# First channel block's products moved into the first stage of an encoder kernel, and its transposes set inside the products

## The chip, the core and the metric

The kernel runs on one core of a Trainium2 chip. The metric is device time in microseconds of one execution, median over runs; lower is better. The engines have short names here: PE is the matrix engine (TensorE; PEld is its loading of weights), DVE is VectorE, ACT is ScalarE, POOL is GpSimd, and SP is the engine whose queue issues all DMAs of the stages spoken of here.

## What is computed

A one-layer encoder over 512 + 1024 rows of 1024 channels and 16 meta rows. Cut to what matters here, the reference does:

```python
h = layer_norm(jnp.concatenate([meta, x], axis=1), ln_in_g, ln_in_b)
proj = x @ lp['w_in']                       # x is h here; 2432 columns
y_rwkv = rwkv7_bidir(proj[..., :RWKV_IN_WIDTH], ...)   # the first 1664 columns
y_attn = axial_gqa(proj[..., RWKV_IN_WIDTH:Q_END], ...) # the last 768: q, k, v
```

Then follow the output projection, a layer norm, a feed-forward block and a second layer norm. The output must be close to float32, so the kernel splits every operand of a large product into a rounded part (`_hi`) and what the rounding left off (`_lo`) and adds three products: hi·hi, hi·lo and lo·hi.

## The kernel before, in words

The kernel is a row of stages, each a block of five instruction streams (SP, POOL, ACT, DVE, PE) that wait for each other through semaphores alone. Between two stages stand a barrier of all engines, a clearing of the old stage's semaphores by POOL, and a second barrier (`clear`, L102). The change touches the first two stages.

**`front`, the first stage.** It walks over 13 tiles of 128 rows (12 of x, one with the meta rows). For tile t: SP loads x; DVE measures it (`stat`, L322 to L328), POOL takes the root (`root`, L229), DVE makes the shift (`centre`, L333), ACT normalises into `hn` (L275), DVE multiplies by the gain (`scale`, L341), POOL adds the bias (`shift`, L235) and counts `hn_done`. PE transposes `hn` in 8 squares into the bank set `tp` (`turn`, L428). ACT rounds that into `h_hi` (`round_off`, L284), DVE subtracts the rest into `h_lo` (`rest`, L351) and counts `lo_done`. Both stay in SBUF for the next stage. PE multiplies the tile with the 768 q, k, v columns (`product`, L442: 48 matmuls, 8 values of k times three parts times widths 512 and 256), where tile t waits for `lo_done` of its own tile and for `qk_done` of tile t-2, which tells that the result bank has been read. ACT squares the result (L291, L292) and copies v (L294), DVE sums (`sums`, L361 and L363), POOL takes the root (`qk_root`, L239), DVE scales the heads (`norm_heads`, L371 to L379, ends with `qk_done`), POOL multiplies by the sine (`swap`, L251, two instructions) and DVE adds (`rotate`, L385 and L389). SP stores the row tile (L215). Each engine's stream has a fixed order: in step t DVE does sums(t-2), stat(t+2), scale(t+1), rest(t), norm_heads(t-2), centre(t+2), rotate(t-2); POOL does qk_root(t-2), shift(t+1), root(t+2), swap(t-2); PE does turn(t), product(t-1).

**`columns`, the second stage.** It makes the other 1664 columns in 13 channel blocks of 128, transposed (channels on partitions). Block m needs its weights loaded (`load`, L527), rounded by ACT (`split`, L605) and subtracted by POOL (`split`, L580, counts `lo_done`). PE then does four groups of 24 matmuls of 388 columns (`group`, L723), one per bank of `mm`, and ACT copies each out of its bank (`evict`, L612). PE starts with a wait for three constants (`const_loaded`, the DMAs of L521 to L523), and so does DVE (L653, first instruction L657). Two blocks' weights fit in memory; block m+2 is loaded when block m has been subtracted.

The functions in full, with the line numbers of the profile:

Of the kernel before, what the change touches and what calls it, by code (L numbers as in the profile page):

```python
# [111 lines left out]
def front(nc, d, hT):  # L112
# [5 lines left out]
    with ExitStack() as ctx:  # L118
        sb, ps, sem = alloc(ctx, nc)
        ident = sb("fr_ident", [P, P])  # L120
        ln_g = sb("fr_ln_g", [P, D])
        ln_b = sb("fr_ln_b", [P, D])
        neg_half = sb("fr_neg_half", [P, 10])
        x_in = sb("fr_x", [P, 2, D])
        hn = sb("fr_hn", [P, 2, D])
# [16 lines left out]
        tp = ps("fr_tp", [P, 4, 512])  # L142
        mm = ps("fr_mm", [P, 2, 2, 512])
# [28 lines left out]
        vec = sem("fr_vec")  # L172

# [8 lines left out]
        with nc.Block() as block:  # L182
            @block.sync
            def _(sp):
# [22 lines left out]
                def step(t):  # L207
# [15 lines left out]
            def _(pool):  # L223
# [7 lines left out]
                def shift(t):  # L231
# [3 lines left out]
                    nc.gpsimd.tensor_tensor(hn[:, t % 2, :], hn[:, t % 2, :], ln_b[:, :], ALU.add).then_inc(hn_done, 1)  # L235

# [17 lines left out]
                def step(t):  # L254
# [14 lines left out]
            def _(act):  # L269
# [26 lines left out]
                def step(t):  # L296
# [122 lines left out]
            def _(pe):  # L419
# [12 lines left out]
                def product(t):  # L432
# [4 lines left out]
                    for k in range(KT):  # L437
                        if t == 0:
# [7 lines left out]
                def step(t):  # L446
                    if is_tile(t):
                        turn(t)
# [3 lines left out]
                slots(step)  # L452


def columns(nc, d, hT):
# [12 lines left out]
    with ExitStack() as ctx:  # L468
# [6 lines left out]
        w_in = sb("co_w", [P, 2, KT, P])  # L475
        w_hi = sb("co_w_hi", [P, 2, KT, P], F32R)
        w_lo = sb("co_w_lo", [P, 2, KT, P], F32R)
# [9 lines left out]
        mm = ps("co_mm", [P, 4, 512])  # L487
        tp = ps("co_tp", [P, 4, 512])
        const_loaded = sem("co_const")
        consts_made = sem("co_consts_made")  # L490
        w_loaded = [sem("co_w0"), sem("co_w1")]
        hi_done = sem("co_hi_done")
        lo_done = sem("co_lo_done")
        group_done = sem("co_group_done")
# [23 lines left out]
        with nc.Block() as block:  # L518
            @block.sync
            def _(sp):  # L520
# [24 lines left out]
                load(0)  # L545
                load(1)
# [23 lines left out]
            def _(pool):  # L570
# [22 lines left out]
                split(0)  # L593
                for i in range(MB):
                    if i + 1 < MB:
                        split(i + 1)
# [4 lines left out]
            def _(act):  # L601
# [31 lines left out]
                split(0)  # L633
                split(1)
# [2231 lines left out]
```

## Time and profile before

| | us |
|---|---|
| median of 3 runs | 2804.73 (2800.19 to 2805.98) |
| the profiled execution, its own time | 2802.56 |
| its span, first to last instruction | 2800.5 |
| PE busy in the span | 2566.7 (92%) |
| DVE busy | 1407.1 (50%) |
| POOL busy | 992.6 (35%) |
| ACT busy | 806.0 (29%) |
| mean granted clock of PE | 0.953 of full |

The first stage takes the first 174 us, the second stage reaches to about 440 us. In the page's view of the span in 40 equal slices (70 us each) PE reads 9 tenths nearly everywhere; the third slice, 140 to 210 us, where the two stages meet, reads 6. Times in the timeline are from the start of the span; a row gives start, duration, engine, line, operation, tiles, the count of merged instructions and in brackets how long the engine idled before and who ended that.

### The profile page before, as it was taken

The page shows a single profiled execution, that of the slowest core. Times are in us where ns is not written, and L with a number is a line of the kernel's source. Part 1 is how long each engine was busy: PE and PEld are TensorE (multiplying, and loading weights), DVE is VectorE, ACT ScalarE, POOL GpSimd, SP SyncE. Part 2 cuts the span into 40 slices and gives each one's busy share as a digit, 9 for nine tenths or more (in the row PEclk, how much of TensorE's full clock was granted, in tenths as well). Part 3 has the DMA queues.
Part 4 walks back from the last instruction along what each step waited for, and adds up shares of the span by engine and source line. Part 5 has one row for each costly group of instructions (what it writes and reads, how often), then busy time and mean ns, then how long its engine had stood idle before and what let it go on. Part 6 is the DMA issues. An engine that isn't in the chain of part 4 may idle for free. (4 is left out here: it accounts for less than half of the span.)

```text
span 2800.5 us, 56079 instructions
## 1 busy us (share of the span) xinstructions
PE 2566.7 (92%) x23399; PEld 2244.7 (80%) x23399; DVE 1407.1 (50%) x2263; ACT 806.0 (29%) x1438; POOL 992.6 (35%) x603
## 2 busy tenths in 40 slices
PE   6969994999968999999958979999999989999996
PEld 5759993555537999999946769999999989999995
DVE  7834544565546776666648942323223453232235
ACT  3311312444333444444431122121121322111211
POOL 4731622466651222222127833322223243222231
PEclk9989996899987999999969989999999999999998
DMA  5312322000012222222133412222222132222211
GB/s 183 130 50 77 100 75 73 16 23 8 8 45 56 84 84 68 62 61 61 34 113 114 133 54 83 66 55 74 60 60 72 48 106 60 60 66 68 60 30 45
DMA packets 207354, 190.89 MB, mean 68 GB/s; under 512 B 16598, under 2 KB 174294, under 8 KB 207162
## 3 DMA queue, kind: packets, MB, share of 16 engines
q1 hardware_dynamic: 207162, 188.09, 22.3%
q8 instruction: 150, 2.46, 0.4%
q14 instruction: 42, 0.34, 0.0%
HBM read 147.16 MB, written 40.89 MB: 67 GB/s over the span
## 5 line engine op out<-in xcount | busy, mean ns | idle before, releaser
L2422 POOL TENSOR_TENSOR ff_w_lo<-w_raw,ff_w_hi 128x1024 fp32r<-128x1024 f32 x132 | 320.6, 2451 | 717.9 <-ACT ff_w_hi L2477 526.2
L2693 PE MATMUL ff_gu<-ff_x_hi,ff_w_hi 128*128 128x384 f32 x1408 | 472.0, 335 | 6.9 <-DVE ff_x_lo L2566 6.9
L2693 PE MATMUL ff_gu<-ff_x_lo,ff_w_hi 128*128 128x384 f32 x1408 | 471.5, 335 | 0.0
L2693 PE MATMUL ff_gu<-ff_x_hi,ff_w_lo 128*128 128x384 f32 x1408 | 471.4, 335 | 0.0
L2575 DVE SCALAR_TENSOR_TENSOR ff_th<-ff_th,ff_gu 128x384 f32<-128x384 f32 x88 | 48.8, 555 | 554.4 <-ACT ff_th L2489 554.4
L2693 PEld LDWEIGHTS ff_gu<-ff_x_hi,ff_w_hi 128*128 128x128 f32 x1408 | 265.1, 188 | 8.2 <-DVE ff_x_lo L2566 7.4
L2693 PEld LDWEIGHTS ff_gu<-ff_x_hi,ff_w_lo 128*128 128x128 f32 x1408 | 265.2, 188 | 0.8
L2693 PEld LDWEIGHTS ff_gu<-ff_x_lo,ff_w_hi 128*128 128x128 f32 x1408 | 265.1, 188 | 0.0
L2588 DVE TENSOR_TENSOR x<-ff_dn,x 128x512 f32<-128x512 f32 x264 | 179.0, 689 | 120.3 <-PE ff_dn L2704 120.0
L2704 PE MATMUL ff_dn<-ff_w_hi,ff_a_hi 128*128 128x512 f32 x528 | 207.3, 393 | 7.1 <-DVE x L2588 7.0
L2704 PE MATMUL ff_dn<-ff_w_hi,ff_a_lo 128*128 128x512 f32 x528 | 207.1, 392 | 0.0
L2704 PE MATMUL ff_dn<-ff_w_lo,ff_a_hi 128*128 128x512 f32 x528 | 207.0, 392 | 0.0
L911 POOL TENSOR_TENSOR at_acc<-at_prob,at_acc 128x512 f32<-128x512 f32 x129 | 165.1, 1279 | 79.0 <-ACT at_prob L970 70.3
L1037 DVE TENSOR_REDUCE at_top<-at_S 128x1 f32<-128x348 f32 (+1 forms) x256 | 122.9, 491 | 137.5 <-PE at_S L1143 137.4
L1532 POOL TENSOR_TENSOR sc_H<-sc_H,sc_WC 128x512 f32<-128x512 f32 x44 | 61.0, 1385 | 348.7 <-DVE sc_H L1717 348.7
L2489 ACT ACTIVATE ff_th<-ff_gu 128x384 f32<-128x384 f32 x88 | 43.3, 493 | 490.0 <-PE ff_gu L2693 490.0
L723 PE MATMUL co_mm<-h_hi,co_w_hi 128*128 128x388 f32 x416 | 143.0, 344 | 25.3 <-POOL co_w_lo L580 25.3
L723 PE MATMUL co_mm<-h_hi,co_w_lo 128*128 128x388 f32 x416 | 142.1, 342 | 0.0
L723 PE MATMUL co_mm<-h_lo,co_w_hi 128*128 128x388 f32 x416 | 141.2, 339 | 0.0
L970 ACT ACTIVATE at_prob<-at_ST 128x512 f32<-128x512 f32 x160 | 92.6, 595 | 126.9 <-PE at_ST L1166 125.9
L2704 PEld LDWEIGHTS ff_dn<-ff_w_hi,ff_a_hi 128*128 128x128 f32 x528 | 100.0, 189 | 28.8 <-issue 8.2
L1811 PE MATMUL sc_lb<-sc_X,sc_G 64*64 64x64 f32 x3200 | 115.2, 222 | 2.1 <-DVE sc_X L1707 2.1
(272 smaller groups left out, 5242.5 us busy)
## 6 DMA issues: line engine op xcount, KB each, us to landing
w_raw<-in_w_ffn_in SPq DMA_DIRECT2D x88, 512.0 KB, 5.0
w_raw<-in_w_ffn_out SPq DMA_DIRECT2D x44, 512.0 KB, 3.7
sc_x<-scratch_chT SPq DMA_DIRECT2D x72, 256.0 KB, 3.2
fr_x<-in_x SPq DMA_DIRECT2D x13, 512.0 KB, 5.0
co_w<-in_w_in SPq DMA_DIRECT2D x13, 512.0 KB, 5.7
scratch_chT<-co_sh SPq DMA_DIRECT2D x8, 785.0 KB, 4.3
scratch_scan<-sc_out SPq DMA_DIRECT2D x24, 260.0 KB, 2.6
mo_sc<-scratch_scan SPq DMA_DIRECT2D x24, 260.0 KB, 3.0
```

Of the source, the lines that this page charges most:

```text
L723: last = nc.tensor.matmul(mm[:, g, 0:WIDTH], w[:, m % 2, k, :], x[:, k, g * WIDTH:(g + 1) * WIDTH], start=(j == 0), stop=(j == len(parts) ...
L911: nc.gpsimd.tensor_tensor(acc[:, u % 2, h, :], prob[:, h, (tile0(u) + i - 1) % ROOM, :], prob_meta[:, u % 2, h, :] if i == 1 else acc[:, u ...
L970: nc.scalar.activation(prob[:, h, n % ROOM, :], ST[:, h, :], ACT.Exp, scale=SCALE).then_inc(exp_done, 1)
L1037: nc.vector.tensor_reduce(top[:, s % 2, c // len(starts), c % len(starts):c % len(starts) + 1], S[:, n % 2, 0:unit_keys(s)[2]], AX.X, ALU. ...
L1532: nc.gpsimd.tensor_tensor(H[:, s], H[:, s], w, ALU.mult).then_inc(h_ok[s], 1)
L1811: last = nc.tensor.matmul(lb[half(c), s, half(h)], G[half(c), un.ring, c, h, half(c)], X[half(c), s, half(h)], start=True, stop=True)
L2422: nc.gpsimd.tensor_tensor(w_lo[:, q, x, :], w[:, q, x, :], w_hi[:, q, x, :].bitcast(F32), ALU.subtract).then_inc(done, 1)
L2489: nc.scalar.activation(th[:, :], gu[:, g, 0, 0:GRP], ACT.Tanh, scale=0.5).then_inc(th_done, 1)
L2575: v = step.inc(nc.vector.scalar_tensor_tensor(out=th[:, :], in0=th[:, :], scalar=1.0, in1=gu[:, g, 0, 0:GRP], op0=ALU.add, op1=ALU.mult))
L2588: nc.vector.tensor_tensor(y[:, t, c], dn[:, n % 4, :], y[:, t, c], ALU.add).then_inc(y_added, 1)
L2693: last = nc.tensor.matmul(gu[:, g, m, 0:GRP], ww[:, q, m, k * P:(k + 1) * P], xx[:, k, g * GRP:(g + 1) * GRP], start=(j == 0), stop=(j == ...
L2704: last = nc.tensor.matmul(dn[:, n % 4, :], aa[:, q, t * P:(t + 1) * P], ww[:, q, 2, c], start=(j == 0), stop=(j == len(parts) - 1))
```

## The change

Three things change together.

1. The two bank sets of PSUM and the five semaphores that count the channel blocks' weights are made in `build` and shared by both stages. The weight buffers `co_w`, `co_w_hi`, `co_w_lo` (two blocks each) are laid over the memory of `fr_x`, `fr_hn` and `fr_ln_g` with `fr_ln_b`, which have the same sizes.
2. In the first stage SP loads the weights of channel blocks 0 and 1 behind the store of row tile 9, once the last tile is normalised. ACT rounds block 0 behind squares(11) and block 1 behind squares(12); POOL subtracts block 0 behind swap(11) and block 1 behind swap(12). PE does the four groups of block 0 behind the last row tile's product. The second stage begins at block 1; its ACT copies block 0's groups out at once.
3. In PE's stream of the first stage, turn(t+1) stands inside product(t), behind k = 1, and no longer ahead of it.

Taking scratch memory in a helper scope puts a barrier of all engines ahead of the first stage, and the shared semaphores add one clearing and one barrier behind the second stage.

```diff
-def front(nc, d, hT):
+def front(nc, d, hT, banks, edge, blocks, signals):
...
+        x_in, hn, ln_g, ln_b = edge
+        co_in, co_hi, co_lo = blocks
...
-        tp = ps("fr_tp", [P, 4, 512])
-        mm = ps("fr_mm", [P, 2, 2, 512])
+        tp, mm = banks[0], banks[1][:, :, :].rearrange("p (q c) n -> p q c n", q=2)
...
                     if is_tile(t + 3) and t >= 0:
                         load(t + 3)
+                    if t == LAST:
+                        sp.wait_ge(normed, LAST + 1)
+                        for m in range(2):
+                            sp.dma_start(co_in[:, m, :, :], d["w_in"].rearrange("(k p) n -> p k n", p=P)[:, :, m * P:(m + 1) * P]).then_inc(co_loaded[m], 16)
                     if is_tile(t - 2):
...
+                def rest_of(m):
+                    pool.wait_ge(hn_done, LAST + 1)
+                    pool.wait_ge(co_hi_done, m + 1)
+                    nc.gpsimd.tensor_tensor(co_lo[:, m, :, :], co_in[:, m, :, :], co_hi[:, m, :, :].bitcast(F32), ALU.subtract).then_inc(co_lo_done, 1)
...
                     if is_tile(t - 2):
                         swap(t - 2)
+                    if t > LAST:
+                        rest_of(t - LAST - 1)
...
+                def round_block(m):
+                    act.wait_ge(tp_done, 2 * (LAST + 1))
+                    for q in range(2):
+                        act.wait_ge(h_stored[q], 16 * (NT // 2))
+                    act.wait_ge(co_loaded[m], 16)
+                    nc.scalar.activation(co_hi[:, m, :, :], co_in[:, m, :, :], ACT.Copy).then_inc(co_hi_done, 1)
...
+                    if t > LAST:
+                        round_block(t - LAST - 1)
...
                     for k in range(KT):
+                        if k == KT // 4 and is_tile(t + 1):
+                            turn(t + 1)
                         if t == 0:
                             pe.wait_ge(w_lo_done, k + 1)
...
                 def step(t):
-                    if is_tile(t):
-                        turn(t)
+                    if t == 0:
+                        turn(0)
                     if is_tile(t - 1):
                         product(t - 1)
 
                 slots(step)
-
-
-def columns(nc, d, hT):
+                pe.wait_ge(co_hi_done, 1)
+                pe.wait_ge(co_lo_done, 1)
+                for g in range(4):
+                    channel_group(pe, nc, tp, blocks, hT, co_group_done, 0, g)
+
+
+def channel_group(pe, nc, mm, blocks, hT, group_done, m, g):
+
+    h_hi, h_lo = hT
+    _, w_hi, w_lo = blocks
+    width = (T_REAL + N_META) // 4
+    parts = [(w, x, k) for k in range(KT) for w, x in ((w_hi, h_hi), (w_lo, h_hi), (w_hi, h_lo))]
+    for j, (w, x, k) in enumerate(parts):
+        last = nc.tensor.matmul(mm[:, g, 0:width], w[:, m % 2, k, :], x[:, k, g * width:(g + 1) * width],
+                                start=(j == 0), stop=(j == len(parts) - 1))
+    last.then_inc(group_done, 1)
+
+
+def columns(nc, d, hT, banks, blocks, signals):
...
-                load(0)
-                load(1)
                 for i in range(MB):
...
-                split(0)
                 for i in range(MB):
-                    if i + 1 < MB:
+                    if 1 < i + 1 < MB:
                         split(i + 1)
...
-                split(0)
-                split(1)
                 for i in range(MB):
                     if 0 < i < MB - 1:
                         split(i + 1)
...
-                for i in range(MB):
+                for i in range(1, MB):
                     pe.wait_ge(lo_done, i + 1)
                     pe.wait_ge(hi_done, i + 1)
                     group(i, 0)
...
-        front(nc, d, (h_hi, h_lo))
+        sb, ps, sem = alloc(keep, nc)
+        banks = (ps("fc_a", [P, 4, 512]), ps("fc_b", [P, 4, 512]))
+        signals = ([sem("co_w0"), sem("co_w1")], sem("co_hi_done"), sem("co_lo_done"), sem("co_group_done"))
+        with ExitStack() as first:
+            rows = alloc(first, nc)[0]
+            edge = (rows("fr_x", [P, 2, D]), rows("fr_hn", [P, 2, D]), rows("fr_ln_g", [P, D]), rows("fr_ln_b", [P, D]))
+        blocks = (sb("co_w", [P, 2, KT, P]), sb("co_w_hi", [P, 2, KT, P], F32R), sb("co_w_lo", [P, 2, KT, P], F32R))
+        front(nc, d, (h_hi, h_lo), banks, edge, blocks, signals)
```

PE where product(0) ends and product(1) begins, before (`fr_tp` and `fr_mm` are the two bank sets; in brackets the semaphores waited for):

```order
L442 MATMUL fr_mm<-fr_w_hi,h_lo 128x512
L442 MATMUL fr_mm<-fr_w_hi,h_lo 128x256
L428 MATMUL fr_tp<-fr_ident,fr_hn 128x128 [waits fr_lo_done,fr_hn_done]
L428 MATMUL fr_tp<-fr_ident,fr_hn 128x128 x7
L442 MATMUL fr_mm<-fr_w_hi,h_hi 128x512 [waits fr_lo_done]
L442 MATMUL fr_mm<-fr_w_hi,h_hi 128x256
```

The eight transposes of tile 2 stand between the two products and the wait for `fr_hn_done` with them. The same eight now, inside product(1) (the bank sets are called `fc_a` and `fc_b`):

```order
L462 MATMUL fc_b<-fr_w_hi,h_lo 128x512
L462 MATMUL fc_b<-fr_w_hi,h_lo 128x256
L446 MATMUL fc_a<-fr_ident,fr_hn 128x128 [waits fr_lo_done,fr_hn_done]
L446 MATMUL fc_a<-fr_ident,fr_hn 128x128 x7
L462 MATMUL fc_b<-fr_w_hi,h_hi 128x512
L462 MATMUL fc_b<-fr_w_hi,h_hi 128x256
```

They look alike, but now these are the rows behind k = 1 of product(1), whose first row, twelve matmuls earlier, holds the wait for `fr_lo_done`.

POOL at the end of the first stage, before, from qk_root(11) to the second stage's first subtract (behind a stage's end a semaphore is reused, and the list names it by its first owner):

```order
L239 TENSOR_TENSOR fr_qk_rstd<-fr_ssq,fr_neg_half 128x10 [waits fr_ssq_done]
L251 TENSOR_TENSOR fr_turned<-fr_qk,fr_sin 128x20x16 [waits fr_out_done,fr_qk_done]
L251 TENSOR_TENSOR fr_turned<-fr_qk,fr_sin 128x20x16
L239 TENSOR_TENSOR fr_qk_rstd<-fr_ssq,fr_neg_half 128x10 [waits fr_ssq_done]
L251 TENSOR_TENSOR fr_turned<-fr_qk,fr_sin 128x20x16 [waits fr_out_done,fr_qk_done]
L251 TENSOR_TENSOR fr_turned<-fr_qk,fr_sin 128x20x16
L182 UNCONDITIONAL_BRANCH
L104 ISA [waits barrier_Pool_Activation_PE_DVE_SP_gather]
L569 UNCONDITIONAL_BRANCH [waits barrier_Pool_Activation_PE_DVE_SP_gather]
```

The two subtracts of the channel blocks' weights come behind the branch into the second stage. The same place now:

```order
L246 TENSOR_TENSOR fr_qk_rstd<-fr_ssq,fr_neg_half 128x10 [waits fr_ssq_done]
L258 TENSOR_TENSOR fr_turned<-fr_qk,fr_sin 128x20x16 [waits fr_out_done,fr_qk_done]
L258 TENSOR_TENSOR fr_turned<-fr_qk,fr_sin 128x20x16
L242 TENSOR_TENSOR co_w_lo<-co_w,co_w_hi 128x1024 [waits co_hi_done,fr_hn_done]
L246 TENSOR_TENSOR fr_qk_rstd<-fr_ssq,fr_neg_half 128x10 [waits fr_ssq_done]
L258 TENSOR_TENSOR fr_turned<-fr_qk,fr_sin 128x20x16 [waits fr_out_done,fr_qk_done]
L258 TENSOR_TENSOR fr_turned<-fr_qk,fr_sin 128x20x16
L242 TENSOR_TENSOR co_w_lo<-co_w,co_w_hi 128x1024 [waits co_hi_done,fr_hn_done]
L180 UNCONDITIONAL_BRANCH
L104 ISA [waits barrier_Pool_Activation_PE_DVE_SP_gather]
L597 UNCONDITIONAL_BRANCH [waits barrier_Pool_Activation_PE_DVE_SP_gather]
```

Each subtract stands behind a swap, the first one ahead of qk_root(12).

PE where the stages meet, before:

```order
L442 MATMUL fr_mm<-fr_w_hi,h_lo 128x512
L442 MATMUL fr_mm<-fr_w_hi,h_lo 128x256
L182 UNCONDITIONAL_BRANCH
L715 UNCONDITIONAL_BRANCH [waits barrier_Pool_Activation_PE_DVE_SP_release]
L723 MATMUL co_mm<-h_hi,co_w_hi 128x388 [waits fr_qk_const,fr_w0,fr_half_made]
```

And now, the last of block 0's 96 matmuls and block 1's first:

```order
L486 MATMUL fc_a<-h_hi,co_w_lo 128x388
L486 MATMUL fc_a<-h_lo,co_w_hi 128x388
L180 UNCONDITIONAL_BRANCH
L740 UNCONDITIONAL_BRANCH [waits barrier_Pool_Activation_PE_DVE_SP_release]
L486 MATMUL fc_a<-h_hi,co_w_hi 128x388 [waits co_hi_done,fr_x1,co_lo_done,fr_half_made]
```

Block 0's four groups moved ahead of the branch; the first matmul behind it is block 1's and still waits for the constants (`fr_half_made` is the reused `const_loaded`).

## Rows read from the trace of the kernel before

**Rows 1.** Timeline where the stages meet: start us, duration us, engine, line [idle before].

```profile
170.36 0.32 SPq L215 DMA_DIRECT2D scratch_qkv<-fr_out  x1
173.77 0.33 SPq L521 DMA_DIRECT2D co_ident<-in_ident  x1
...
179.42 0.17 DVE L657 TENSOR_SCALAR co_keep<-co_mu 128x13 f32<-128x13 f32 x1 [9.09 <-DMA co_k_k<-in_k_k]
...
182.40 4.67 POOL L580 TENSOR_TENSOR co_w_lo<-co_w,co_w_hi 128x1024 fp32r<-128x1024 f32 x2 [8.21 <-ACT co_w_hi L605]
...
184.84 0.66 PE L723 MATMUL co_mm<-h_hi,co_w_hi 128*128 128x388 f32 x1 [25.34 <-POOL co_w_lo L580]
```

**Rows 2.** DMA issues from 169 to 200 us: KB each, us from issue to landing.

```profile
co_w<-in_w_in SPq DMA_DIRECT2D x3, 512.0 KB, 6.1
scratch_qkv<-fr_out SPq DMA_DIRECT2D x1, 384.0 KB, 2.3
co_k_k<-in_k_k SPq DMA_DIRECT2D x1, 256.0 KB, 4.8
```

**Rows 3.** DMA issues of a later stage, 1451 to 1452.3 us, the same columns.

```profile
mo_gn_g<-in_gn_g SPq DMA_DIRECT2D x1, 256.0 KB, 3.6
```

**Rows 4.** ACT's timeline: copying out the fourth group of blocks 0 and 1.

```profile
204.66 0.63 ACT L612 ACTIVATE co_raw<-co_mm 128x372 f32<-128x372 f32 x3 [3.75 <-PE co_mm L723]
...
221.54 0.63 ACT L612 ACTIVATE co_raw<-co_mm 128x372 f32<-128x372 f32 x3 [3.75 <-PE co_mm L723]
```

**Rows 5.** Stretches: length, busy PE, PEld, DVE, ACT, POOL, PE's granted clock, DMA.

```profile
159.00:160.00 1.00, 0.50 (x4) 0.18 (x2) 0.70 (x1) 0.46 (x1) 1.00 (x1) 1.00 0.00 0
...
163.00:164.00 1.00, 0.00 (x0) 0.00 (x0) 0.11 (x1) 0.00 (x0) 0.81 (x1) 0.53 0.95 387
...
190.00:191.00 1.00, 1.00 (x7) 1.00 (x6) 0.00 (x0) 0.00 (x0) 0.00 (x0) 0.82 0.00 0
```

**Rows 6.** POOL's timeline at the end of the first stage: swap(11), qk_root(12).

```profile
158.92 2.33 POOL L251 TENSOR_TENSOR fr_turned<-fr_qk,fr_sin 128x320 f32<-128x320 f32 x2 [1.93 <-DVE fr_qk L379]
163.19 1.96 POOL L239 TENSOR_TENSOR fr_qk_rstd<-fr_ssq,fr_neg_half 128x10 f32<-128x10 f32 x1 [1.94 <-DVE fr_ssq L363]
```

**Rows 7.** Timeline of the same stretch, DVE: the last instruction of rotate(11).

```profile
161.35 0.82 DVE L389 TENSOR_TENSOR fr_out<-fr_out,fr_turned 128x640 f32<-128x640 f32 x1 [1.65 <-POOL fr_turned L251]
```

**Rows 8.** PE's timeline over one row tile in mid-stage.

```profile
100.00 1.09 PE L428 MATMUL fr_tp<-fr_ident,fr_hn 128*128 128x128 f32 x8 [1.02 <-POOL fr_hn L235]
100.84 0.59 PE L442 MATMUL fr_mm<-fr_w_hi,h_hi 128*128 128x512 f32 x2
...
110.44 0.77 PE L428 MATMUL fr_tp<-fr_ident,fr_hn 128*128 128x128 f32 x5 [1.02 <-POOL fr_hn L235]
```

**Rows 9.** POOL's timeline over the same row tile: shift, then swap.

```profile
97.55 2.39 POOL L235 TENSOR_TENSOR fr_hn<-fr_hn,fr_ln_b 128x1024 f32<-128x1024 f32 x1 [0.85 <-DVE fr_hn L341]
...
100.87 2.36 POOL L251 TENSOR_TENSOR fr_turned<-fr_qk,fr_sin 128x320 f32<-128x320 f32 x2
```

**Rows 10.** DVE's timeline over it: rest, the end of norm_heads, the end of rotate.

```profile
97.39 1.28 DVE L351 TENSOR_TENSOR h_lo<-fr_tp,h_hi 128x512 fp32r<-128x512 f32 x2
...
100.41 0.28 DVE L379 TENSOR_TENSOR fr_qk<-fr_qk,fr_gain 128x128 f32<-128x128 f32 x1
...
103.33 0.82 DVE L389 TENSOR_TENSOR fr_out<-fr_out,fr_turned 128x640 f32<-128x640 f32 x1 [0.84 <-POOL fr_turned L251]
```

**Rows 11.** DVE's timeline: sums(1), where DVE waits for PE's product by way of ACT.

```profile
51.81 0.82 DVE L361 TENSOR_REDUCE fr_ssq<-fr_square 128x10 f32<-128x640 f32 x1 [1.18 <-ACT fr_square L292]
```

**Rows 12.** DVE's timeline, early: two subtracts, the second under POOL's L235.

```profile
17.51 0.95 DVE L345 TENSOR_TENSOR fr_w_lo<-fr_out,fr_w_hi 128x768 fp32r<-128x768 f32 x1
18.38 3.10 DVE L345 TENSOR_TENSOR fr_w_lo<-fr_w,fr_w_hi 128x768 fp32r<-128x768 f32 x1
```

**Rows 13.** POOL's timeline, early: the first instruction of the stage, and that L235.

```profile
0.75 0.11 POOL L224 MEMSET fr_neg_half<- 128x10 f32 x1 [0.29 <-POOLq L2860]
...
17.67 2.99 POOL L235 TENSOR_TENSOR fr_hn<-fr_hn,fr_ln_b 128x1024 f32<-128x1024 f32 x1 [4.59 <-DVE fr_hn L341]
```

More of the change, by code:

```diff
@@ L120, in front @@
         ident = sb("fr_ident", [P, P])
-        ln_g = sb("fr_ln_g", [P, D])
-        ln_b = sb("fr_ln_b", [P, D])
+        x_in, hn, ln_g, ln_b = edge
+        co_in, co_hi, co_lo = blocks
         neg_half = sb("fr_neg_half", [P, 10])
-        x_in = sb("fr_x", [P, 2, D])
-        hn = sb("fr_hn", [P, 2, D])
         stats = sb("fr_stats", [P, 2, 12])
@@ L172, in front @@
         vec = sem("fr_vec")
+        co_loaded, co_hi_done, co_lo_done, co_group_done = signals
         def is_tile(t):
@@ L474, in columns @@
         neg_half = sb("co_neg_half", [P, 2 * TILES])
-        w_in = sb("co_w", [P, 2, KT, P])
-        w_hi = sb("co_w_hi", [P, 2, KT, P], F32R)
-        w_lo = sb("co_w_lo", [P, 2, KT, P], F32R)
+        w_in, w_hi, w_lo = blocks
         raw = sb("co_raw", [P, 2, ST])
@@ L486, in columns @@
         lora = sb("co_lora", [P, ST])
-        mm = ps("co_mm", [P, 4, 512])
-        tp = ps("co_tp", [P, 4, 512])
+        mm, tp = banks
         const_loaded = sem("co_const")
         consts_made = sem("co_consts_made")
[L491 to L494, printed above, removed]
+        w_loaded, hi_done, lo_done, group_done = signals
         raw_done = sem("co_raw_done")
@@ L720, in group @@
                     wait(pe, raw_done, EVICTED[-1] * (m - 1) + EVICTED[g])
-                    parts = [(w, x, k) for k in range(KT) for w, x in ((w_hi, h_hi), (w_lo, h_hi), (w_hi, h_lo))]
-                    for j, (w, x, k) in enumerate(parts):
-                        last = nc.tensor.matmul(mm[:, g, 0:WIDTH], w[:, m % 2, k, :], x[:, k, g * WIDTH:(g + 1) * WIDTH],
-                                                start=(j == 0), stop=(j == len(parts) - 1))
-                    last.then_inc(group_done, 1)
+                    channel_group(pe, nc, mm, blocks, hT, group_done, m, g)
                 def turn(m):
@@ L2756, in build @@
         h_lo = keep.enter_context(nc.sbuf_tensor("h_lo", [P, KT, (NT + 1) * P], F32R))
-        front(nc, d, (h_hi, h_lo))
+        sb, ps, sem = alloc(keep, nc)
[6 more added lines that the diff above has]
+        front(nc, d, (h_hi, h_lo), banks, edge, blocks, signals)
         if upto >= 2:
-            columns(nc, d, (h_hi, h_lo))
+            columns(nc, d, (h_hi, h_lo), banks, blocks, signals)
     if upto >= 4:
```

## The prediction

> **What bounds the kernel now.** I read the stretches with PE's clock first, then the timeline where the first two stages meet, then one row tile of the first stage on PE, POOL and DVE, and last the DMA issues. Where the stages meet, PE stands still. Its last product of the first stage ends at 159.5 (the stretch from 159 to 160 is half busy [rows 5]), and its next matmul starts at 184.84, after 25.34 us of idle time that the subtract of block 0's weights ends [rows 1]. In the gap POOL and DVE finish the last row tiles, SP's last store is issued at 170.36 and lands 2.3 later, the next stage starts at 173.77, the constants are there at 179.42, and the weights are loaded, rounded and, at 182.40 + 4.67 / 2 = 184.74, subtracted [rows 1, 2]. Behind the gap the second stage is PE alone: block 1's fourth group follows block 0's by 221.54 - 204.66 = 16.88 us with no other wait [rows 4], so what moves block 1 moves the end of the stage and, as every later stage starts behind a barrier, the end of the kernel.
>
> In mid-stage the first stage is bound by DVE and POOL, not by PE. A row tile takes 110.44 - 100.00 = 10.44 us, of which PE waits 1.02 for POOL's shift [rows 8]. DVE hardly rests: it waits 0.84 for the swap, and POOL's shift waits 0.85 for DVE's scale [rows 9, 10]; scale, shift, root, swap, rotate, sums, scale is the ring that sets the period. PE's own work is 0.84 for the eight transposes and 110.44 - 1.02 - 100.84 = 8.58 for a product, 9.42 in all.
>
> **The transposes inside the products.** Nothing of PE's work is saved, only where it waits. Product(t) no longer stands behind turn(t+1), but it still waits for `qk_done` of tile t-2, which DVE gives at 100.41 + 0.28 = 100.69 [rows 10]; it started at 100.84 [rows 8]. So it starts 0.15 earlier, takes the eight transposes in after twelve of its matmuls, about 2.1 us (12/48 of 8.58), and ends at 100.69 + 9.42 = 110.1, 0.7 later than the 109.42 of before. Who waits for that: sums follows rotate in DVE's stream, at 103.33 + 10.44 + 0.82 = 114.6, so product and squares have 4 us of room. The transposes end near 100.69 + 2.1 + 0.8 = 103.6, and the next rest begins at 97.39 + 10.44 = 107.8 [rows 10]; the rounding between them has room too. In mid-stage the edit is worth nothing and costs nothing, since the ring does not pass through PE.
>
> It is worth something once, early. Sums(1) waits 1.18 us for product(1) [rows 11], which before stood behind the transposes of tile 2, whose bias add came late. Now product(1) can start when its own `rest` is done, so I take this wait as gone and the ring as 1.18 earlier from there on; the bound on the other side is 0.
>
> **Block 0's products in the first stage.** SP issues both loads behind the store of row tile 9, three tiles ahead of the end, some 25 us before the stage's last store. A weight load of this size took 6.1 [rows 2] and ACT's rounding stands behind squares(11), so block 0 is rounded well before POOL is free; only the two issues stand ahead of the stores of tiles 10 to 12, which wait for DVE anyway. POOL subtracts block 0 behind swap(11). That swap ended at 158.92 + 2.33 = 161.25 [rows 6]; it now ends 1.18 earlier, and 0.29 later for the barrier added at the program's start, bounded by the idle ahead of the stage's first instruction, which holds one barrier already [rows 13]. The subtract takes 4.67 / 2 = 2.34 [rows 1]. PE starts block 0 at 161.25 - 1.18 + 0.29 + 2.34 + 0.1 (the hop from 184.74 to 184.84) = 162.8.
>
> Here two engines meet that did not before: rotate(11) on DVE and the subtract on POOL both start when swap(11) ends (rotate 0.1 later [rows 6, 7]). Early in the stage a DVE subtract that takes 0.95 alone took 3.10 when it began under POOL's L235, and that L235 took 2.99, against 2.39 in mid-stage, when a DVE subtract had begun 0.16 before it [rows 9, 12, 13]. So the later one waits for the other. POOL is first here by 0.1, so I take 0 for its subtract; the other bound is 0.82, DVE's whole instruction. DVE's rotate then ends up to 2.34 late, qk_root(12) comes up to 3 us late, and the second subtract does the same to rotate(12). The stage's last store, which landed at 172.7, comes by 178 at the latest, still under PE's block 0. The Trainium skill, "SBUF — State Buffer", section "Who interferes with whom", says that a DVE instruction with two SBUF inputs and a GpSimd instruction that reads SBUF share a port pair which the first to issue holds to its end. The trace agrees (0.95 against 3.10), and by that rule POOL's price is 0 or DVE's 0.82, as bounded above.
>
> PE stands still from about 159 to 162.8. Its clock fell to half at 163.06 (the stretch from 163 to 164 has a mean of 0.53), 3.5 us after its last matmul [rows 5], so this pause of 3.3 to 3.8 us lies on the edge. I take it as fallen. Block 0 then costs what it cost before, 204.66 - 184.84 = 19.82 to its last copy-out [rows 1, 4]. Of this the slow start is 19.82 - 16.88 - 0.2 = 2.74: at 190.36, by the stretch's mean of 0.82, the clock is full again [rows 5]. The other bound is no fall, 2.74 less. PE ends block 0 at 162.8 + 19.8 = 182.6, and this now ends the stage.
>
> **The start of the second stage.** From the landing of the last store (170.36 + 2.3) to the stage's first DMA lay 1.1 us [rows 1, 2], so it starts at 183.7. The weights no longer matter; the constants do, for PE and DVE both wait for them: 179.42 - 173.77 = 5.65 [rows 1], hence 189.4. The load of `k_k` took 4.8 of this with two weight loads behind it; the like load of another stage took 3.6 [rows 2, 3], so 1.2 less is possible. In these 5.65 us ACT copies block 0's four groups out, which before lay beside block 1's products; block 2's load follows the constants at once and has all of block 1 to land. PE's clock has fallen in the pause of 6.8 us, so block 1 now bears the slow start that block 0 bore: its last copy-out comes at 189.4 + 19.8 = 209.2, where it came at 221.54. That is 12.3 earlier. One more clearing and barrier stand behind the stage; the 1.1 us between the stages hold two barriers and a clearing, so half of it, 0.55 (bounds 0 and 1.1). Net gain: 12.3 - 0.55 = 11.8 us.
>
> The profiled execution took 2802.56, 2.06 over its span of 2800.5 and 2.17 under the median of 2804.73. By its own time the changed kernel takes 2790.8; I give the median, 2804.73 - 11.8 = 2792.9.
>
> **The rivals.** (1) The clock stays full through the short pause, or the constants land faster: 2.74, 1.2, or both, and the small bounds, a gain of 14 to 16.5, 2788 to 2791. The pause is close to the 3.5 us that the clock held before, which speaks for it; that POOL's subtract cannot start before the swap's end speaks against it. (2) The weights come late: POOL reaches its subtract, which stands in order ahead of qk_root(12), and waits for ACT's copy. Each microsecond past 160.4 moves block 0 and the last row tile alike; the gain falls under 5.6 us, to 2800 or so, if the rounding ends past 166.6. Load and rounding have some 15 us for 6.1 and about 1, which speaks against it. (3) Slower: taking the transposes in the middle of an accumulation costs PE each time, when it leaves the product and when it returns. PE has 1.02 us of slack a tile; if the two turns cost over that, PE becomes the bound, and at 1.02 + 11.8 / 12 = 2.0 us a tile the gain is gone; at 2.6 us the kernel takes 2804.73 + 7 = 2812. Against it: before, the first matmul of a product started 0.84 after the first transpose [rows 8], so one turn costs nearly nothing where it shows.
>
> **How the numbers follow.** My forecast, a gain of 9.5 to 13, gets 0.62; rival 1 gets 0.22; rival 2, or another cause that eats half the gain, 0.1; rival 3 gets 0.04; 0.02 is left. The range runs from rival 1's 2788.5 to the forecast with its costs at the upper bounds (11.8 less 1.18, 0.82 and 0.55 is 9.2, or 2795.5) and some of the 5.8 us that the runs of one kernel spread over: 2788.5 to 2798. A change under 0.2% (5.6 us) is about what a measurement of this kernel can't tell from none. Faster 0.86, the same 0.10, slower 0.04.
>
> **What would show it.** After the change, PE's idle time ahead of block 0 is near 3.5 us and ended by POOL's subtract; the clock is half for the first 5 us of block 0 or not at all; sums(1) no longer waits; the row tiles keep 10.44 us; the constants, not the weights, end PE's wait of about 6.8 us ahead of block 1; block 1's last copy-out stands near 209. A row tile over 11 us, or a wait of ACT's rounding for its load, would prove me wrong.

## The result, and the profile after

The changed kernel takes 2788.7 us in the median of its runs (2778.3 to 2792.45), the kernel before, run beside it, 2804.43: a ratio of 0.994, 95% interval 0.9928 to 0.9952, or 13.5 to 20.2 us less. The forecast was 11.8. So the change helps as foretold, but the gain was put too small. The profiled execution took 2790.77 (span 2789.0), 11.8 under the profiled one of before; that this equals the forecast is chance, as shown below.

The timeline where the stages meet, of the changed kernel, answers to [rows 1, 6, 7] (start us, duration us, engine, line, idle before in brackets):

```profile
160.08 2.34 POOL L258 TENSOR_TENSOR fr_turned<-fr_qk,fr_sin 128x320 f32<-128x320 f32 x2 [1.93 <-DVE fr_qk L397]
162.38 2.34 POOL L242 TENSOR_TENSOR co_w_lo<-co_w,co_w_hi 128x1024 fp32r<-128x1024 f32 x1
...
162.52 2.88 DVE L407 TENSOR_TENSOR fr_out<-fr_out,fr_turned 128x640 f32<-128x640 f32 x1 [1.66 <-POOL fr_turned L258]
...
164.86 0.66 PE L486 MATMUL fc_a<-h_hi,co_w_hi 128*128 128x388 f32 x1 [3.38 <-POOL co_w_lo L242]
...
184.39 0.33 SPq L551 DMA_DIRECT2D co_ident<-in_ident  x1
...
189.22 0.69 PE L486 MATMUL fc_a<-h_hi,co_w_hi 128*128 128x388 f32 x1 [5.70 <-DMA co_k_k<-in_k_k]
```

The pause of 25.34 us is now two, 3.38 ended by POOL's subtract and 5.70 ended by the constant `k_k`. Between them block 0 takes 189.22 - 5.70 - 164.86 = 18.66.

ACT's timeline: block 0's four groups copied out at the stage's start, and block 1's fourth group, which stood at 221.54 [rows 4].

```profile
184.41 1.85 ACT L639 ACTIVATE co_raw<-fc_a 128x388 f32<-128x388 f32 x7 [21.01 <-PEq L105]
...
207.71 0.64 ACT L639 ACTIVATE co_raw<-fc_a 128x372 f32<-128x372 f32 x3 [3.68 <-PE fc_a L486]
```

Stretches of the changed kernel, columns as in [rows 5], the third number from the right being PE's granted clock:

```profile
163.00:164.00 1.00, 0.00 (x0) 0.00 (x0) 1.00 (x1) 0.40 (x1) 1.00 (x1) 1.00 0.00 0
164.00:165.00 1.00, 0.14 (x1) 0.17 (x2) 1.00 (x1) 0.00 (x0) 0.72 (x1) 0.90 0.00 0
165.00:168.00 3.00, 3.00 (x10) 3.00 (x11) 1.30 (x3) 0.00 (x0) 1.58 (x1) 0.50 0.33 131
169.00:183.00 14.00, 14.00 (x81) 14.00 (x80) 4.94 (x6) 0.00 (x0) 4.70 (x3) 1.00 0.07 28
190.00:192.00 2.00, 2.00 (x8) 2.00 (x8) 1.97 (x2) 1.06 (x1) 0.01 (x1) 0.50 0.07 16
```

The clock was full through the pause and fell as block 0 began; three to four us later it was full again. Block 1 began at half clock too. Before, block 0 had run at half clock for 190.36 - 184.84 = 5.5 us.

PE's timeline over a row tile in mid-stage, against [rows 8]; L446 are the transposes, L462 the product:

```profile
91.42 0.58 PE L462 MATMUL fc_b<-fr_w_hi,h_hi 128*128 128x512 f32 x2 [1.01 <-issue]
...
93.59 1.03 PE L446 MATMUL fc_a<-fr_ident,fr_hn 128*128 128x128 f32 x8
94.38 0.59 PE L462 MATMUL fc_b<-fr_w_hi,h_hi 128*128 128x512 f32 x2
...
101.87 0.58 PE L462 MATMUL fc_b<-fr_w_hi,h_hi 128*128 128x512 f32 x2 [0.89 <-issue]
```

The period is 10.45, as before. The eight transposes take 94.38 - 93.59 = 0.79 out of the product, no more than when they stood ahead of it, and PE's idle time has moved to the product's start.

### The profile page after: what moved, and what is told of

Its sections match the earlier page's. It is cut to its first block and busy times, and to the rows that moved or that the text cites. A ratio compares the mean times of both kernels' runs of the same rounds, so it can differ in the third digit from the quotient of the medians.

```text
span 2789.0 us, 56110 instructions
## 1 busy us (share of the span) xinstructions
PE 2570.4 (92%) x23399; PEld 2248.6 (81%) x23399; DVE 1412.1 (51%) x2263; ACT 808.3 (29%) x1438; POOL 993.7 (36%) x603
## 5 line engine op out<-in xcount | busy, mean ns | idle before, releaser
L486 PE MATMUL fc_a<-h_hi,co_w_hi 128*128 128x388 f32 x416 | 143.2, 344 | 9.1 <-DMA co_k_k<-in_k_k 5.7
L486 PE MATMUL fc_a<-h_hi,co_w_lo 128*128 128x388 f32 x416 | 141.6, 340 | 0.0
L486 PE MATMUL fc_a<-h_lo,co_w_hi 128*128 128x388 f32 x416 | 141.6, 340 | 0.0
```

Of the source, the lines that this page charges most:

```text
L486: last = nc.tensor.matmul(mm[:, g, 0:width], w[:, m % 2, k, :], x[:, k, g * width:(g + 1) * width], start=(j == 0), stop=(j == len(parts) ...
```

## The experiments

**Where the time was won.** Every later stage starts at a barrier, so each profile tells by its first DMAs how far a stage is ahead. First the changed kernel again.

> The changed kernel itself once more, for a second profile. In the first one the second stage ended 13.9 us earlier than before and the kernel 11.8 earlier, where the median of the runs is 15.7 earlier. Theory: up to the second stage's end nothing differs between runs, so that end stands within 0.5 us of 426.7 again, and what separates 11.8 from 15.7 lies behind it, in stages that the change does not touch, where the granted clock rises and falls at other places. Rival: the gain of the first two stages itself differs between runs (the pause ahead of block 0 falls under half clock or not), and the second stage's end moves by 1.5 to 3 us with it.

```diff
  (the changed kernel, nothing edited)
```

2787.79 against 2803.11 before, 0.9946 (0.993 to 0.9963). Rows of its timeline:

```profile
163.98 0.66 PE L486 MATMUL fc_a<-h_hi,co_w_hi 128*128 128x388 f32 x1 [3.33 <-POOL co_w_lo L242]
...
206.73 0.63 ACT L639 ACTIVATE co_raw<-fc_a 128x372 f32<-128x372 f32 x3 [3.68 <-PE fc_a L486]
...
426.71 0.34 SPq L896 DMA_DIRECT2D at_ident<-in_ident  x1
...
804.74 0.33 SPq L1457 DMA_DIRECT2D sc_ident<-in_ident  x1
```

The same rows of the changed kernel's first profile, the starts of the third and fourth stage, and under them those of the kernel before:

```profile
427.67 0.34 SPq L896 DMA_DIRECT2D at_ident<-in_ident  x1
...
805.73 0.33 SPq L1457 DMA_DIRECT2D sc_ident<-in_ident  x1
```

```profile
441.24 0.33 SPq L875 DMA_DIRECT2D at_ident<-in_ident  x1
...
820.30 0.33 SPq L1436 DMA_DIRECT2D sc_ident<-in_ident  x1
```

The lead is how much earlier than before a stage's first DMA stands. At the third stage it is 441.24 - 427.67 = 13.57 in the first profile and 14.53 in the second; at the fourth, 14.57 and 15.56; at the last, by the same DMA of each (1646.58 before, 1634.35 and 1630.84 after), 12.23 and 15.74. So the first two stages give 13.6 to 14.5, the third 1.0 more in both profiles, and the first profile lost 2.3 again in the fourth and fifth stages. The change touches none of these three later stages. The theory held but for its 0.5: the second stage's end moved by 0.96 us.

> The kernel before once more, for a second profile of it. In the first, block 0 took 19.82 us from its first matmul to its fourth copy-out and block 1's fourth copy-out stood at 221.54. Theory: the length of half clock at block 0's start differs between executions, so block 0 takes between 18.6 and 19.9 and that copy-out stands between 220 and 222; the first profile's 19.82 was one end of this. Rival: before, behind a pause of 25 us, it is 19.8 every time.

```diff
  (the kernel before, nothing edited)
```

2804.66 against 2805.07, 1.0002 (0.9991 to 1.0013). Its rows for block 0's first matmul and its fourth copy-out:

```profile
185.19 0.66 PE L723 MATMUL co_mm<-h_hi,co_w_hi 128*128 128x388 f32 x1 [25.30 <-POOL co_w_lo L580]
...
205.07 0.63 ACT L612 ACTIVATE co_raw<-co_mm 128x372 f32<-128x372 f32 x3 [3.75 <-PE co_mm L723]
```

Block 0 took 19.88 again: of the kernel before I had expected it shorter in some executions, and two profiles (with turns_alone, which keeps this part, three: 203.42 - 183.64 = 19.78) show none. Its last stage began at 1650.27, 3.7 later than in the first profile, from a third stage 0.4 later: stages four and five vary by themselves by 3 us.

**The parts apart.**

> The kernel before with only the transposes moved into the products. Theory, from the profile of the change (the wait of sums(1) went from 1.18 to 0.60 us, the period stayed 10.44): the first stage ends 0.6 earlier, less than the runs can tell, a ratio of 0.999 to 1.001. Rival of the prediction: the wait goes whole, 1.2 us. Rival on the other side: PE loses 0.9 us a tile where the product starts late for DVE, and 12 tiles give the first stage 2 us or more.

```diff
   for k in range(KT):
+      if k == KT // 4 and is_tile(t + 1):
+          turn(t + 1)
...
-  if is_tile(t):
-      turn(t)
+  if t == 0:
+      turn(0)
```

2799.23 against 2803.11, 0.9985 (0.9974 to 0.9996). DVE's sums(1), PE's clock while product(1) runs, and ACT's copy-out of block 1's fourth group:

```profile
50.53 0.81 DVE L361 TENSOR_REDUCE fr_ssq<-fr_square 128x10 f32<-128x640 f32 x1
...
42.50:45.00 2.50, 2.50 (x19) 2.25 (x18) 2.46 (x5) 1.09 (x2) 1.65 (x2) 1.00 0.55 208
...
220.30 0.63 ACT L614 ACTIVATE co_raw<-co_mm 128x372 f32<-128x372 f32 x3 [3.75 <-PE co_mm L725]
```

The rival, which is the prediction's own term, is right here: the wait of 1.18 is gone whole and block 1 is 1.24 earlier. In the changed kernel it was not gone; the same rows of its profile:

```profile
52.87 0.82 DVE L379 TENSOR_REDUCE fr_ssq<-fr_square 128x10 f32<-128x640 f32 x1 [0.58 <-ACT fr_square L308]
...
42.50:45.00 2.50, 2.50 (x11) 2.31 (x10) 2.33 (x7) 0.62 (x1) 1.97 (x1) 0.50 0.64 187
```

Product(1) ran at half clock to past 45 there, and from its first matmul to ACT's square of its result it took 12.1 us, in turns_alone 11.1. The transposes stand in the same place in both, so the half clock leaves the wait of 0.58. The other profiles with the transposes inside agree that the wait goes by the execution: there is none in warm, pool_first, consts_early, loads_behind_10 and all_three_again, and 0.54 to 0.74 in after_again, no_added_barriers, loads_behind_11 and all_three. So the first step of the sum turns on the clock too. The interval of the runs reaches from 1.1 to 7.3 us; what of it goes beyond 1.2 no row shows.

> The changed kernel with the transposes put back ahead of the products. Theory: nearly the whole gain, a ratio to the kernel before of 0.994 to 0.9955, the start of block 0 within 1 us of the changed kernel's 164.9. Rival: without the moved transposes product(12) ends 2 us earlier against POOL's subtract, PE's pause grows from 3.4 to 5.4 us, and block 0's slow start costs as much as before, 2.7 in place of 1.7 us: 1 us more.

```diff
-      if k == KT // 4 and is_tile(t + 1):
-          turn(t + 1)
...
-  if t == 0:
-      turn(0)
+  if is_tile(t):
+      turn(t)
```

2788.74 against 2803.11, 0.9945 (0.9923 to 0.9967): the whole gain, within what the runs can tell. PE's first matmul of block 0, PE's clock a few us later, ACT's fourth copy-out of block 1:

```profile
164.43 0.66 PE L484 MATMUL fc_a<-h_hi,co_w_hi 128*128 128x388 f32 x1 [3.88 <-POOL co_w_lo L242]
...
168.00:170.00 2.00, 2.00 (x8) 2.00 (x7) 1.93 (x5) 0.00 (x0) 0.13 (x1) 0.50 0.00 0
...
209.08 0.63 ACT L637 ACTIVATE co_raw<-fc_a 128x372 f32<-128x372 f32 x3 [3.68 <-PE fc_a L484]
```

The pause grew by 0.5, not by 2, so the rival's cause is out. Its price came all the same: block 0 was at half clock longer and took 19.81, and this profile is 1.4 to 2.4 behind the changed kernel's at the copy-out. A pause of 3.39 in consts_early, below, was followed by 19.82, so the half us more of pause need not be the reason.

> The changed kernel without the barrier that it adds at the program's start and without the clearing and barrier that it adds behind the second stage. Theory: the added barrier also made the first loads land late (the first multiply by ln_g waited 1.93 in place of 0.67 us and the first stage stands 1.46 later), so the first stage starts 1.2 to 1.5 earlier, the third stage another 0.35: 1.5 to 1.9 us less than the changed kernel. Rival: the late landing is scatter of the loads, and only 0.3 + 0.35 = 0.65 us go.

```diff
-  rows = alloc(first, nc)[0]
+  rows = lambda name, shape: first.enter_context(nc.sbuf_tensor(name, shape, F32))
...
-  sb, ps, sem = alloc(ctx, nc)                                    # in columns
+  sb, ps, sem = alloc(ctx, nc, [*signals[0], *signals[1:]])       # cleared with the stage's own
```

2787.1 against 2803.11, 0.994 (0.9922 to 0.9957), which the runs can't tell from the changed kernel's 2787.79. DVE's first multiply by the gain, in this kernel, then in the first and the second profile of the changed kernel:

```profile
9.49 1.23 DVE L359 TENSOR_TENSOR fr_hn<-fr_hn,fr_ln_g 128x1024 f32<-128x1024 f32 x1 [0.61 <-DMA fr_ident<-in_ident]
```

```profile
10.83 1.23 DVE L359 TENSOR_TENSOR fr_hn<-fr_hn,fr_ln_g 128x1024 f32<-128x1024 f32 x1 [1.93 <-DMA fr_ident<-in_ident]
```

```profile
9.64 1.23 DVE L359 TENSOR_TENSOR fr_hn<-fr_hn,fr_ln_g 128x1024 f32<-128x1024 f32 x1 [0.55 <-DMA fr_ident<-in_ident]
```

The rival is right: the barrier costs 0.15 (these rows) to 0.3 (POOL's first instruction of the stage stands at 1.07 with it, at 0.75 without), and the other 1.2 us of the first profile are loads that landed later in that one execution. At the other end, from block 1's copy-out to the third stage's first DMA, lie 219.7 us before, 219.96 and 219.98 in the changed kernel, 219.59 in this one: 0.27 to 0.38 for the clearing and barrier. Its block 1 ran longer than the changed kernel's:

```profile
188.32 0.69 PE L486 MATMUL fc_a<-h_hi,co_w_hi 128*128 128x388 f32 x1 [5.79 <-DMA co_k_k<-in_k_k]
...
208.32 0.63 ACT L639 ACTIVATE co_raw<-fc_a 128x372 f32<-128x372 f32 x3 [3.68 <-PE fc_a L486]
```

That is 20.00 to the copy-out, where the changed kernel took 18.49 and 18.59, and it eats what the barriers give.

**The slow starts and the pauses.**

> The changed kernel with 13 matmuls of 512 columns, whose results nothing reads, on TensorE between the last product and block 0. By the rows of a product they take some 0.24 us each, 3.1 in all, and fill the pause of 3.4 us. Theory: the slow start of block 0 (half clock for 3.4 us, 1.7 us lost) comes of that pause; without it the clock stays full, block 0 takes 16.9 to 17.0 instead of 18.65 us and the second stage starts 1.7 earlier. Rival of the prediction: block 0 bears 2.74 us of slow start, so it takes 15.9. Rival on the other side: the granted clock falls there whatever the engine does, and block 0 takes 18.65 still.

```diff
   slots(step)
+  for _ in range(13):
+      nc.tensor.matmul(tp[:, 0, 0:512], h_hi[:, 0, 0:P], w_hi[:, 0, 0:512], start=True, stop=True)
   pe.wait_ge(co_hi_done, 1)
```

2784.48 against 2803.77, 0.9932 (0.9916 to 0.9947). PE's timeline and clock:

```profile
159.06 3.13 PE L474 MATMUL fc_a<-fr_w_hi,h_hi 128*128 128x512 f32 x13
162.64 0.42 PE L488 MATMUL fc_a<-h_hi,co_w_hi 128*128 128x388 f32 x1 [0.44 <-POOL co_w_lo L242]
...
163.00:179.00 16.00, 16.00 (x93) 16.00 (x92) 6.63 (x9) 0.00 (x0) 6.66 (x4) 1.00 0.12 49
```

With work in the pause the clock stays full and block 0 takes 17.1 us. So the slow start does come of the pause, and cost 18.66 - 17.1 = 1.6, as the theory had it, not 2.74. Block 0 also began 1.3 to 2.2 earlier than in the changed kernel's profiles, and sums(1), far ahead of the edit, 1.5 to 2.3 earlier; that is the execution, not the edit, and the 3.3 us between 2784.48 and 2787.79 are not all the pause's.

> The changed kernel with GpSimd's subtract of block 0 ahead of qk_root(11) instead of behind swap(11), and the second subtract behind swap(12) as before. Theory: the 3.4 us of pause ahead of block 0 are GpSimd's order alone, since block 0 is rounded at 155.1; block 0 starts at 161.6 with a full clock and ends at 178.5 in place of 183.5; the last row tiles come 1.3 later for the subtract and up to 3 earlier because rotate(11) is no longer held, and are stored by 178. 5 us less than the changed kernel. Rival: the last store then ends the stage at 179.5 or later and 1 to 2 of the 5 us are lost. Rival: qk_root(11), 1.3 late, holds DVE and through it product(12) or the squares, and the gain is under 2 us.

```diff
+  if t == LAST + 1:
+      rest_of(0)
   if is_tile(t - 2):
       qk_root(t - 2)
...
-  if t > LAST:
-      rest_of(t - LAST - 1)
+  if t == LAST + 2:
+      rest_of(1)
```

2781.95 against 2803.77, 0.992 (0.9906 to 0.9934), 5.8 under the changed kernel's 2787.79. POOL, DVE's rotate(11), and ACT's copy-out:

```profile
153.16 2.41 POOL L242 TENSOR_TENSOR co_w_lo<-co_w,co_w_hi 128x1024 fp32r<-128x1024 f32 x1 [0.95 <-ACT co_w_hi L303]
...
162.03 0.83 DVE L409 TENSOR_TENSOR fr_out<-fr_out,fr_turned 128x640 f32<-128x640 f32 x1 [1.68 <-POOL fr_turned L258]
...
200.70 0.63 ACT L641 ACTIVATE co_raw<-fc_a 128x372 f32<-128x372 f32 x3 [3.68 <-PE fc_a L488]
```

Block 0 follows the last product without a pause, at 159.26, and takes 17.04 at full clock. By the rows 3.4 of the 5.8 is the pause and 1.6 the slow start. And rotate(11), which took 2.88 when POOL's subtract had begun 0.14 before it, takes 0.83: the hold of DVE was POOL's, as forecast.

> The changed kernel with the second stage's three constants loaded in the first stage, into the memory of one raw weight slot that is no longer used. Theory: the 5.7 us that TensorE waits ahead of block 1 are the landing of k_k and nothing else; what is left is the boundary and ACT's first copy-out, which frees the first bank: 1.5 us, and with so short a pause no fall of the clock. 4.2 + 1.4 = 5.6 us less than the changed kernel. Rival: the clock has a slow start all the same and 4.2 are gained. Rival: TensorE waits for ACT's copies group by group, and under 3 us are gained.

```diff
   if t == LAST:                                    # SP, first stage
+      sp.wait_ge(w_lo_done, KT)
+      for to, of in zip(consts, (d["ident"], d["mu"], d["k_k"].partition_broadcast(P))):
+          sp.dma_start(to, of).then_inc(const_loaded, 16)
...
-  sp.dma_start(k_k[:, :], d["k_k"].partition_broadcast(P)).then_inc(const_loaded, 16)   # columns; ident, mu too
```

2781.16 against 2803.77, 0.9912 (0.9897 to 0.9928). PE's first matmul of block 1, PE's clock in block 0 and in block 1, block 1's fourth copy-out:

```profile
186.35 0.41 PE L489 MATMUL fc_a<-h_hi,co_w_hi 128*128 128x388 f32 x1 [1.54 <-ACT co_raw L635]
...
168.00:170.00 2.00, 2.00 (x8) 2.00 (x8) 1.44 (x3) 0.00 (x0) 0.49 (x1) 0.50 0.00 0
...
186.50:203.00 16.50, 16.50 (x95) 16.50 (x96) 6.97 (x4) 3.67 (x10) 2.40 (x1) 1.00 0.39 113
...
203.50 0.63 ACT L635 ACTIVATE co_raw<-fc_a 128x372 f32<-128x372 f32 x3 [3.67 <-PE fc_a L489]
```

The pause ahead of block 1 is 1.54, its clock stays full, and it takes 203.50 - 186.35 = 17.15 in place of 18.49: 4.2 and 1.3 gained, as the theory had it. Block 0 had the longer half clock in this profile.

> The subtract of block 0 ahead of qk_root(11), the constants in the first stage, and no added barriers, together. Theory: the three add up, 5 + 5.6 + 0.65 = 11 us less than the changed kernel, a ratio to the kernel before of 0.9905. Rival: with TensorE's end of block 0 at 178.5 the last row tile's store ends the stage and 1 to 2 us of it are lost, 0.991.

> The kernel with all three edits once more. Theory: 11 to 12 us under the changed kernel, a ratio to the kernel before of 0.990, block 1's fourth copy-out near 196.4 again. Rival: the first comparison was favoured by its few runs, and the ratio is 0.992, that of one edit alone.

```diff
  (the edits of no_added_barriers, pool_first and consts_early together)
```

2776.2 against 2803.77, 0.9895 (0.9877 to 0.9913), and again 2775.83 against 2805.07, 0.9907 (0.9892 to 0.9922): some 12 us less than the changed kernel, 28 less than before. ACT's fourth copy-out of block 1:

```profile
196.43 0.63 ACT L637 ACTIVATE co_raw<-fc_a 128x372 f32<-128x372 f32 x3 [3.67 <-PE fc_a L491]
```

The copy-out stands 25.1 before that of [rows 4], in the second profile (196.81) 24.7. The edits nearly add up; PE's pause ahead of block 1 is 2.20 and 1.85 there in place of 1.54, since the last store, which landed 0.5 behind PE's last matmul in the first profile, now ends the first stage. The rival named this cause; it cost 0.7 at most, not 1 to 2.

**How much cover the loads have.**

> The changed kernel with the two early weight loads issued behind the store of row tile 10, some 8 us later. They are issued near 155.5, land 4.9 to 6 later at 160.4 to 161.5, and the rounding takes 1.1: 161.5 to 162.6, where GpSimd ended swap(11) at 162.4 (161.5 in the second profile). Theory: what covers the loads is just used up; block 0 starts 0 to 1 us later and the time is that of the changed kernel. Rival: the cover was smaller than counted, since the store of tile 10 and the loads share the queue, and block 0 comes over 2 us later.

> The same with the loads behind the store of row tile 11. Theory (the prediction's rival 2 on purpose): issued near 163.7, landed at 169, rounded at 170, subtracted at 172.4, so block 0 starts 7 to 8 us later than in the changed kernel; behind a pause of 11 us its slow start lasts longer; the second stage starts 7.5 to 9 later, and half of the gain is gone: a ratio to the kernel before of 0.997. Rival: the last row tiles, which GpSimd's subtract now holds up, end the stage instead, and it starts over 10 us later.

```diff
-  if t == LAST:
+  if t == LAST + 1:        # loads_behind_10: ahead of the wait for tile 11's store
       sp.wait_ge(normed, LAST + 1)
       for m in range(2): ...
# loads_behind_11: the same lines behind the store of tile 11
```

2787.12 against 2801.66, 0.9945 (0.9925 to 0.9965), and 2796.06, 0.9979 (0.9963 to 0.9994). Behind tile 10: POOL's subtract, two instructions of DVE, PE's first matmul of block 0; under them the second kernel's first matmul of block 0 and copy-out:

```profile
161.14 2.85 POOL L242 TENSOR_TENSOR co_w_lo<-co_w,co_w_hi 128x1024 fp32r<-128x1024 f32 x1 [0.28 <-ACT co_w_hi L301]
...
160.96 0.83 DVE L407 TENSOR_TENSOR fr_out<-fr_out,fr_turned 128x640 f32<-128x640 f32 x1 [1.66 <-POOL fr_turned L258]
...
162.55 1.47 DVE L381 TENSOR_SCALAR fr_ssq<-fr_ssq 128x10 f32<-128x10 f32 x1
...
164.14 0.66 PE L486 MATMUL fc_a<-h_hi,co_w_hi 128*128 128x388 f32 x1 [4.18 <-POOL co_w_lo L242]
```

```profile
170.94 0.66 PE L486 MATMUL fc_a<-h_hi,co_w_hi 128*128 128x388 f32 x1 [10.47 <-POOL co_w_lo L242]
...
213.99 0.64 ACT L639 ACTIVATE co_raw<-fc_a 128x372 f32<-128x372 f32 x3 [3.68 <-PE fc_a L486]
```

Issued at 154.0 in place of 147.4, some 6.6 us later, the loads have just used up their cover: POOL waits 0.28 for ACT. Behind tile 11 block 0 comes 6.1 to 7 later than in the changed kernel and 6.3 to 7.3 of the gain are gone at block 1's copy-out. By the medians 5.6 us of gain are left. So rival 2's price was right, and its cover too. That behind 10.5 us of pause the slow start would be longer was wrong: block 0 took 195.50 - 5.81 - 170.94 = 18.75.

## Why the prediction was right in its steps and short in its size

Right are the steps: POOL's subtract ends the first pause (3.38, forecast 3.3 to 3.8), the constants the second, the row tile keeps its period, the transposes cost nothing inside the product, POOL is not slowed by DVE (2.34) and DVE is held by POOL. The Trainium skill, "SBUF — State Buffer", section "Who interferes with whom", lets the later of the two wait for the whole instruction of the first; rotate(11)'s 2.88 against 0.83, and in loads_behind_10 POOL's 2.85 against 2.34 when DVE began 0.18 before it, agree.

The sum, term by term, for the first and the second profile of the changed kernel (us):

| term | forecast | measured | adds to the gain |
|---|---|---|---|
| start of block 0 | 162.8 | 164.86, 163.98 | -2.1, -1.2 |
| block 0 | 19.82 | 18.66, 18.67 | +1.2, +1.15 |
| its end to the first DMA of the stage | 1.1 | 0.87, 0.87 | +0.2 |
| constants | 5.65 | 4.83, 4.62 | +0.8, +1.0 |
| block 1 to its fourth copy-out | 19.82 | 18.49, 18.59 | +1.3, +1.2 |
| clearing and barrier behind the stage | 0.55 | 0.27 | +0.3 |
| lead at the third stage | 11.8 | 13.57, 14.53 | |
| third stage (see below) | none | 1.0 shorter | +1.0, +1.0 |
| lead at the fourth stage | 11.8 | 14.57, 15.56 | |

The step that failed is the size of the slow start. I took the 2.74 us that before's one execution showed and charged it to both blocks. In the two profiles of the changed kernel it cost 1.6 in block 0 (against 17.1 at full clock) and 1.3 to 1.4 in block 1 (against 17.15). The other kernels, which differ in what stands around the same matmuls, show its spread (us; block 0 to PE's last matmul, block 1 to its fourth copy-out):

| kernel | pause ahead of block 0 | block 0 | pause ahead of block 1 | block 1 |
|---|---|---|---|---|
| changed, first profile | 3.38 | 18.66 | 5.70 | 18.49 |
| changed, second profile | 3.33 | 18.67 | 5.49 | 18.59 |
| no_added_barriers | 3.34 | 18.67 | 5.79 | 20.00 |
| consts_early | 3.39 | 19.82 | 1.54 | 17.15 |
| block0_alone | 3.88 | 19.81 | 5.73 | 19.11 |
| loads_behind_10 | 4.18 | 19.27 | 5.79 | 18.80 |
| loads_behind_11 | 10.47 | 18.75 | 5.81 | 18.49 |
| warm | filled | 17.12 | 5.61 | 18.94 |
| pool_first | none | 17.04 | 5.62 | 18.78 |
| all_three | none | 17.05 | 2.20 | 17.16 |

Behind fifteen of these pauses, 3.33 to 10.47 us long, stands a slow start, behind those of 1.54 and 2.20 none. It costs 1.3 to 2.9, in the mean 2.0 in block 0 and 1.75 in block 1. So 2.74 lay near the top of what it costs, and I charged it twice. My bound was no fall at all, and rival 1 asked whether the clock falls, where the question was for how long. What sets that length stays open.

The constants took 4.6 to 4.9 in all eight profiles that load them at the stage's start, not 5.65; this went the way of the bound that I had named, and the forecast did not use it. Only one weight load stands behind them now, where there were two; that this is the reason no run shows. The measured 2788.7 lies within rival 1's 2788 to 2791, but of its two reasons only the faster constants came; the clock fell.

Against these stands one error the other way: block 0 starts 1.2 to 2.1 late. Sums(1) still waited 0.5 to 0.6 for a product at half clock, and DVE had come late before that: sums(0) began at 41.76 and 40.91, before at 40.11, of which the barrier is 0.3. The rest goes back to early loads that landed later: DVE's measuring of a row tile that it had waited for began at 35.78 and 34.94, before at 34.15. That this error took back part of the others is luck.

The third stage's 1.0 is not shown to be the change's. That stage's length, by these stretches from its first DMA to that of the fourth (the kernel before, no_added_barriers, warm), goes with PE's granted clock and PE's busy time (the second number):

```profile
441.24:820.30 379.06, 339.10 (x1540) 195.73 (x1540) 206.66 (x367) 154.76 (x273) 208.81 (x159) 0.91 0.07 22
427.91:804.54 376.63, 336.71 (x1540) 193.80 (x1540) 206.43 (x367) 154.69 (x273) 208.64 (x159) 0.93 0.07 22
424.25:803.93 379.68, 339.96 (x1540) 196.66 (x1540) 206.65 (x367) 154.86 (x273) 208.84 (x160) 0.91 0.07 22
```

All kernels share the code of this stage. Where the clock is 0.93, PE is busy 2.4 less than before and the stage 2.4 shorter. The changed kernel's 378.06 and 378.03 (clock 0.92) lie between no_added_barriers and warm, so the 1.0 is within the scatter of executions. From the fourth stage's first DMA to that of the last the two profiles of before differ by 3.4 us, those of the changed kernel by 2.5. What the change gives by the rows is the 13.6 to 14.5 of the first two stages, which the runs' 13.5 to 20.2 include; whether the rest of the median's 15.7 is anything but scatter stays open.

## What to carry to other kernels

When a pause is cut short, cost what comes after it as a spread, not by the one slow start that the profile happens to show: this work shows 1.3 to 2.9 us for the same matmuls. Read the new pause at once for its own last waiter: here POOL's order (5.8 us by the runs, 5.0 by the rows) and three small constants (6.6 and 5.5) were each worth about a third or more of what the whole change gave, and needed no new work, only the same work asked for earlier. Compare two kernels at the stage starts, and with more than one profile each, before explaining a difference in the total.

## What the runs showed that I had not expected

- How long PE stays at half clock after a pause does not follow the length of the pause. In the table above block 0 took 18.67 behind 3.3 us, 19.82 behind 3.4 and 18.75 behind 10.5; behind before's 25.3 it took 19.8 to 19.9 to its copy-out, in three profiles.
- POOL holds DVE also in an instruction with one input: sums' `tensor_scalar` of 128x10, which takes 0.17, took 1.47 in loads_behind_10 and ended with POOL's subtract (162.55 + 1.47 = 164.02 against 161.14 + 2.85 = 163.99). The `tensor_reduce` just ahead of it ran through. The same section of the Trainium skill's "SBUF — State Buffer" names `tensor_scalar` among those that can contend and `tensor_reduce` as one that does not; these rows agree.
